# Inverting the unit-triangular chunk matrices: where the transposed blocks of each level are made

**Profile.** How to read it: one execution, slowest core, us unless ns; L and a number is a source line. 1 busy time by engine, 2 the same in 40 slices (tenths; PEclk the granted TensorE clock), 3 DMA queues, 4 the chain that set the end, 5 groups by cost and what they waited for, 6 DMA issues and landing times.

```text
span 1987.8 us, 44255 instructions
## 1 busy us (share of the span) xinstructions
PE 1702.6 (86%) x17970; PEld 962.9 (48%) x17970; DVE 835.2 (42%) x1522; ACT 638.2 (32%) x1218; POOL 242.3 (12%) x270
## 2 busy tenths in 40 slices
PE   5998895987778777897889779999998797799996
PEld 2444543544444444444655664354446655663452
DVE  1567524111111112376655753151357647543331
ACT  3414611000000000335534535252245426523442
POOL 0002211111111111005112100000002103000001
PEclk8998996999999999998999799999998999999998
DMA  9759015999999999611000003110211000013101
GB/s 359 262 190 301 1 50 222 367 422 425 425 425 424 424 424 422 256 65 42 4 3 2 3 4 126 43 43 32 80 43 34 4 2 2 4 65 105 43 1 42
DMA packets 75099, 307.76 MB, mean 155 GB/s; under 512 B 10908, under 2 KB 22300, under 8 KB 57888
## 3 DMA queue, kind: packets, MB, share of 16 engines
q1 hardware_dynamic: 63280, 291.98, 37.4%
q0 software_dynamic: 5360, 9.33, 1.3%
q10 hardware_dynamic: 6272, 3.81, 0.7%
HBM read 301.01 MB, written 16.52 MB: 160 GB/s over the span
## 4 chain that ended last, share of the span: by engine, by line
PE 73%; DVE 10%; another core or an unknown queue 6%; ACT 5%; issue 4%; ACTq 1%; DMA 1%; DVEq 0%; POOL 0%; POOLq 0%
PE bank L522 12%; PE bank L2323 12%; PE bank L2339 6%; PE bank L1066 6%; PE bank L572 4%; PE bank L2161 3%; PE bank L2245 3%; PE bank L1037 2%; PE bank L565 2%; PE bank L538 2%; DVE arena L1645 1%; PE bank L2185 1%; PE bank L2173 1%; ACT arena L1078 1%
## 5 line engine op out<-in xcount | busy, mean ns | idle before, releaser
L522 PE MATMUL bank<-hT,arena 128*128 128x512 f32 (+1 forms) x640 | 287.2, 604 | 3.8 <-ACTq L1079 2.4
L2323 PE MATMUL bank<-arena 128*64 128x256 f32 x1792 | 214.5, 396 | 68.4 <-remote 68.4
L2323 PEld LDWEIGHTS bank<-arena 128*64 128x64 f32 x1792 | 133.9, 142 | 159.1 <-issue 108.6
L522 PEld LDWEIGHTS bank<-hT,arena 128*128 128x128 f32 (+1 forms) x640 | 122.4, 193 | 161.4 <-issue 156.9
L2929 DVE COPY arena<-bank 128x256 f32<-128x256 f32 x32 | 13.6, 425 | 329.6 <-PE bank L2331 329.6
L2339 PE MATMUL bank<-arena 128*64 128x512 f32 x448 | 104.0, 607 | 16.3 <-remote 16.3
L2583 ACT ACTIVATE arena<-bank 128x512 f32<-128x512 f32 x32 | 19.1, 597 | 292.8 <-PE bank L2339 292.8
L1078 ACT ACTIVATE arena<-bank 128x512 f32<-128x512 f32 (+2 forms) x124 | 73.2, 590 | 117.4 <-PE bank L522 79.0
L1066 PE MATMUL bank<-arena 128*128 128x512 f32 x256 | 110.4, 593 | 0.0
L572 PE MATMUL bank<-hT,arena 128*128 128x512 f32 x224 | 106.7, 615 | 2.2 <-remote 2.2
L554 PE MATMUL bank<-arena 64*64 64x64 f32 x3200 | 75.8, 237 | 32.8 <-DVE arena L1645 15.0
(11 more groups left out here) (454 smaller groups left out, 2881.2 us busy)
## 6 DMA issues: line engine op xcount, KB each, us to landing
arena<-w_gate SPq DMA_DIRECT2D x28, 2048.0 KB, 30.5
arena<-w_up SPq DMA_DIRECT2D x28, 2048.0 KB, 21.0
arena<-w_down SPq DMA_DIRECT2D x28, 2048.0 KB, 26.3
arena<-w_ada SPq DMA_DIRECT2D x12, 2048.0 KB, 20.0
arena<-w_in SPq DMA_DIRECT2D x10, 2048.0 KB, 10.1
arena<-w_out SPq DMA_DIRECT2D x6, 2048.0 KB, 8.0
arena<-w_in SPq DMA_DIRECT2D x6, 1536.0 KB, 7.2
hT<-w_up SPq DMA_DIRECT2D x4, 2048.0 KB, 20.9
```

The source lines that it names most:

```text
L522: m = pe.matmul(bank[b][0:w, :], slot2(n)[:, k, c:c + w], hT[:, k, :], start=(k == 0), stop=(k == KD - 1))
L2323: mm = pe.matmul(bank[b][c * CAP:(c + 1) * CAP, 0:FE // 2], XT[j][:, k % 4, k // 4, :], e_slot(e_at(e, i), KD)[:, k, c * (FE // 2):(c + 1) ...
```

**Timings so far.**

- time, median of 3 runs: 1992.57 us (1991.77 to 1993.93)
- the profiled execution: 1989.61 us, span 1987.8 us
- TensorE matmul busy: 1702.6 us, 86% of the span
- VectorE (DVE) / ScalarE (ACT) busy: 835.2 us, 42% / 638.2 us, 32%
- mean granted TensorE clock: 0.957 of full speed
- `across`, L554: 3200 records (two for a matmul), 75.8 us busy
- `back`, L565: 3200 records, 77.6 + 62.7 us in its two largest groups
- `take_over`, L1645: x100, 47.9 us busy, mean 481 ns; VectorE waited 56.5 us for L565 ahead of it
- transposes of levels 1 to 4, L1670 (GDN) / L1799 (RWKV), 128x512: x48 / x32, 711 ns each
- transpose of level 0, L1657 / L1789, 128x512: 711 ns each
- `y_far` copies, L1147, 64x128 or 64x256: x200, 66.3 us busy, mean 331 ns
- a PSUM eviction by ScalarE, 128x512, L1078: mean 590 ns

**Reference program.**

```python
def gated_delta_chunked(q, k, v, g, beta):          # chunks of c = 64 tokens, both directions
    ...
    a_mat = beta[..., :, None] * jnp.einsum('nhcid,nhcjd->nhcij', k, k) * d_strict
    rhs = jnp.concatenate([beta[..., None] * v, (beta * gam)[..., None] * k], axis=-1)
    sol = lax.linalg.triangular_solve(a_mat, rhs, left_side=True, lower=True, unit_diagonal=True)
    u0, w = sol[..., :dv], sol[..., dv:]
    ...
    _, o = lax.scan(step, s0, (w, u0, p_intra, q_g, k_d, g_end))
```

**Patch.** There is no `y_far` any more. Y changes its layout: `Y[half(g), f, s, h]` now holds the transpose of `T[half(f), g, s, h]`, so that `back` finds every block of Y on the partitions where it needs it. Both halves are made from T in each of levels 0 to 4: the blocks for partitions 0 to 63 by TensorE (`turned`, 8 transposes of 64x64 into PSUM, ahead of `across`), fetched by one ScalarE activation (`turned_moved`), and those for partitions 64 to 127 by VectorE (`turn`, two transposes of 64x256 from either half of the partitions). At level 1 `turned` writes into the same banks as `across`, and ScalarE fetches it once `across` is done; at later levels it has banks 4 to 7, and some waits of TensorE move ahead of level 2 for that. At level 0 Y was there without a transpose and T was made by one; now T is made the same way, and Y is made again from T by the two units above. At the last level VectorE transposes T into Bn in the old layout (128x512), once `across` no longer needs Bn, and `take_over` writes into Bn; what uses the inverse reads Bn. ScalarE had one wait for Y, two copies, the wait for `across` and one copy of V in a level and direction, and has now one wait for the transposes, one copy, the wait for `across` and the copy of V.

```diff
+            def turned(d, b, at, T):
+                T = placed(T)
+                for s in range(2):
+                    for h in range(2):
+                        cols = slice(at + (2 * s + h) * CG, at + (2 * s + h + 1) * CG)
+                        for f in range(2):
+                            m = pe.transpose(bank[b + f][half(0), cols], T[half(f), 0, s, h], ident[half(f), half(f)])
+                m.then_inc(sem(f"g_y_done{d}"), 1)
             def back(d, Y, V, last):
...
-                            y = Y[half(g), g, s, h] if f == g else y_far[d][half(g), cols]
-                            v = V[half(g), f, s, h]
+                            y, v = Y[half(g), f, s, h], V[half(g), f, s, h]
...
                     for l in range(1, LEVELS):
                         for d in range(2):
                             t_full[d].wait()
                             if l == 1:
                                 for b in (2 * d, 2 * d + 1):
                                     pe.wait_ge(bank_free[b], 1)
+                            if l == 2 and d == 0:
+                                for n in gam_full:
+                                    n.wait()
+                            if l == 2 and d == 1:
+                                kk_free.wait()
+                            turned(d, 2 * d if l == 1 else 4 + 2 * d, 256 if l == 1 else 0, g_T[d])
                             across(d, g_Bn[d], g_T[d]).then_inc(sem(f"g_v_done{d}"), 1)
                         for d in range(2):
-                            far_full[d].wait(2)
+                            y_full[d].wait(3)
                             v_full[d].wait()
                             back(d, g_Y[d], g_V[d], l == LEVELS - 1).then_inc(sem(f"g_t_done{d}"), 1)
...
-            def changed_half(d, Y, l):
-
-                for g in range(2):
-                    dst, src = y_far[d][half(g)], Y[half(1 - g), 256 * g:256 * g + 256]
-                    if l > 0:
-                        dst, src = renewed(dst, l, 1 - d), renewed(src, l, 1 - d)
-                    act.activation(dst, src, ACT.Copy).then_inc(sem(f"y_far_full{d}"), 1)
+            def turned_moved(d, Y, l):
+
+                b, at = (2 * d, 256) if l == 1 else (4 + 2 * d, 0)
+                dst, src = two(Y[half(0)]), banks[half(0), b:b + 2, at:at + 256]
+                if l > 1:
+                    dst, src = renewed(dst, l - 1, 1 - d), renewed(src, l - 1, 1 - d)
+                act.activation(dst, src, ACT.Copy).then_inc(sem(f"g_y_full{d}"), 1)
...
-                    for d in range(2):
-                        y_full[d].wait()
-                        changed_half(d, g_Y[d], 0)
                     if ht > 0:
                         raw((6, 2)[ht - 1], 2)
                     for l in range(1, LEVELS):
                         for d in range(2):
+                            y_done[d].wait()
+                            if l == 1:
+                                v_done[d].wait()
+                            turned_moved(d, g_Y[d], l)
                             if l > 1:
-                                y_full[d].wait()
-                                changed_half(d, g_Y[d], l - 1)
-                            v_done[d].wait()
+                                v_done[d].wait()
                             if l == 1:
                                 pt_full[d].wait()
                             product_moved(d, g_V[d], l, -1.0)
...
+                def turn(d, Y, T):
+
+                    n_t[d] += 1
+                    dve.wait_ge(sem(f"g_t_full{d}"), n_t[d])
+                    for f in range(2):
+                        dve.transpose(Y[half(1), 256 * f:256 * f + 256], T[half(f), 256:512]).then_inc(sem(f"g_y_full{d}"), 1)
...
                         chain(dve.scalar_tensor_tensor(blocks(g_Y[d]), blocks(g_Y[d]), -1.0, over_blocks(const2("I64")), ALU.mult, ALU.add))
-                        dve.sem_inc(sem(f"g_y_full{d}"), 1)
                         dve.transpose(g_T[d], g_Y[d]).then_inc(sem(f"g_t_full{d}"), 1)
-                        n_t[d] += 1
+                        turn(d, g_Y[d], g_T[d])
                     for d in range(2):
                         chain(dve.tensor_tensor(by_head(g_PT[:, d, ht]), kq, by_head(g_V[d]), ALU.mult))
                         dve.sem_inc(sem(f"g_pt_full{d}"), 1)
                     dve.sem_inc(sem("g_kk_free"), 1)
                     for l in range(1, LEVELS):
                         for d in range(2):
-                            t_done[d].wait()
                             if l < LEVELS - 1:
+                                t_done[d].wait()
                                 take_over(d, g_T[d], l, False).then_inc(sem(f"g_t_full{d}"), 1)
-                                n_t[d] += 1
-                                dve.wait_ge(sem(f"g_t_full{d}"), n_t[d])
-                                dve.transpose(g_Y[d], g_T[d]).then_inc(sem(f"g_y_full{d}"), 1)
+                                turn(d, g_Y[d], g_T[d])
                             else:
-                                take_over(d, g_Y[d], l, True).then_inc(sem(f"g_y_full{d}"), 1)
+                                v_done[d].wait(LEVELS - 1)
+                                chain(dve.transpose(g_Bn[d], g_T[d]))
+                        if l == LEVELS - 1:
+                            for d in range(2):
+                                t_done[d].wait()
+                                take_over(d, g_Bn[d], l, True).then_inc(sem(f"g_y_full{d}"), 1)
...
```

More of the change, by code:

```diff
@@ L645, in gdn_chunks @@
                     for d in range(2):
-                        y_full[d].wait(LEVELS)
+                        y_full[d].wait()
                         o = pieces(bank[2 * d])
@@ L770, in rwkv_chunks @@
                             t_full[d].wait()
+                            if l == 2 and d == 0 and ct == 1:
+                                k_free.wait()
+                            if l == 2 and d == 0 and ct == 0:
+                                pe.wait_ge(sem("r_k_free"), 2)
+                            turned(d, 2 * d if l == 1 else 4 + 2 * d, 256 if l == 1 else 0, r_bt[:, ct, d])
                             across(d, r_Bn[d], r_bt[:, ct, d]).then_inc(sem(f"g_v_done{d}"), 1)
                         for d in range(2):
-                            far_full[d].wait(2)
+                            y_full[d].wait(3)
                             v_full[d].wait()
                             back(d, r_kmt[:, ct, d], r_kr[:, ct, d, 0], l == LEVELS - 1).then_inc(sem(f"g_t_done{d}"), 1)
[L776 to L779, removed]
                     for d in range(2):
-                        y_full[d].wait(LEVELS)
+                        y_full[d].wait()
                         o = pieces(bank[2 * d])
@@ L1207, in act_second @@
                             value_tile(j)
-                v_done, u_done, pt_full, y_full = [[Count(act, sem(f"{n}{d}")) for d in range(2)] for n in
-                                                   ("g_v_done", "g_u_done", "g_pt_full", "g_y_full")]
+                v_done, u_done, pt_full, y_done = [[Count(act, sem(f"{n}{d}")) for d in range(2)] for n in
+                                                   ("g_v_done", "g_u_done", "g_pt_full", "g_y_done")]
                 w_done = Count(act, sem("g_w_done"))
@@ L1284, in act_second @@
                 args_full, k_done, w_done = Count(act, sem("r_args_full")), Count(act, sem("r_k_done")), Count(act, sem("g_w_done"))
-                v_done, u_done, y_full = [[Count(act, sem(f"{n}{d}")) for d in range(2)] for n in ("g_v_done", "g_u_done", "g_y_full")]
+                v_done, u_done, y_done = [[Count(act, sem(f"{n}{d}")) for d in range(2)] for n in ("g_v_done", "g_u_done", "g_y_done")]
                 def decays(ct, d):
@@ L1317, in act_second @@
                         move(d, r_BT[d], bank[d])
-                    for d in range(2):
-                        y_full[d].wait()
-                        changed_half(d, r_kmt[:, ct, d], 0)
                     for l in range(1, LEVELS):
                         for d in range(2):
+                            y_done[d].wait()
+                            if l == 1:
+                                v_done[d].wait()
+                            turned_moved(d, r_kmt[:, ct, d], l)
                             if l > 1:
-                                y_full[d].wait()
-                                changed_half(d, r_kmt[:, ct, d], l - 1)
-                            v_done[d].wait()
+                                v_done[d].wait()
                             product_moved(d, r_kr[:, ct, d, 0], l, 1.0)
@@ L1637, in dve_second @@
                         convolve(i, 0, 5)
-                e_full, gam_full, t_done = [[Count(dve, sem(f"{n}{d}")) for d in range(2)] for n in
-                                            ("g_e_full", "g_gam_full", "g_t_done")]
+                e_full, gam_full, t_done, v_done = [[Count(dve, sem(f"{n}{d}")) for d in range(2)] for n in
```

(17 more changed lines are left out.)

43 lines of the change are left out of this document (15 added, 28 removed).

**Effect.** Change in run time: +1.0%.

The changed kernel takes 2011.75 us (median of 4 runs, 2009.3 to 2015.19) against 1992.17 us before (median of 4 runs, 1987.48 to 1993.93): ratio 1.0103, 95% interval 1.0078 to 1.0129, about 20 us slower. By the interval it is 16 to 26 us. The profiled execution took 2009.44 us, with a span of 2007.6 us and a mean granted TensorE clock of 0.965 (0.957 before).

The account below looks back on a forecast made before the run. A loop of short dependent steps, no engine's busy share, was taken as the bound. Terms of -4, +5 and +6 us sum to +7, less 2 for unseen slack: +5, giving 1997.5 us, range 1986 to 2007.

Parts of the forecast that it names:

- the pair at 0.1 us more than the long one: Six passes limited by VectorE: two short transposes cost 0.1 us more, 0.2 a level for two directions, +5 us.
- The last level was put at 0.1 us a pass: End of all ten passes: VectorE's two extra long transposes at the last level cost about +0.1 us.
- The four passes that should gain: Passes where VectorE has little else to do: four levels each gain about 0.25 us, -4 us.
- the right second loop: Same four passes: take-over, two transposes, other take-over, `turned` and `across`, `back`, some waits; 3.2 us a level.
- the longest chain: Level where VectorE has little else to do: take-over, transpose, two far copies, product copy, `back`; 3.44 us before.
- +5 us to level 1: Level 1 of all ten passes: two fetches of about 0.6 us wait for `across`, partly offset, +0.5 us each.
- Level 0's extra short transposes: Level 0 of the passes: they add nothing where TensorE's projections cover them.

**Why the prediction had the direction and missed the size.**

The prediction said 1997.5 us, 5 us slower, in a range of 1986 to 2007. Measured was 2011.75 us, 20 us slower (ratio 1.0103, 1.0078 to 1.0129).

**The main cause: VectorE's pairs of short transposes, which don't overlap with what stands around them.** In levels 1 to 4 one VectorE transpose of 128x512 for each direction became two of 64x256. The prediction put the pair at 0.1 us more than the long one; it is 0.3 us more. In GDN's first pass, where VectorE has no idle time, take-overs of the two directions were 1.10 us apart before and are 1.40 us apart after, and a level went from 3.63 to 4.32 us where the prediction had added 0.2. With that extra alone put into the kernel before (one more VectorE transpose of 64x128, 0.31 us, into a spare tile, ahead of each of the old ones) the kernel took 2005.09 us, ratio 1.0071 (1.0051 to 1.0091): 14 us (10 to 18 by the interval) of the 20, with nothing changed on TensorE or ScalarE. The ten passes of the inversion took 173.9 us before, 196.5 after and 190.2 with the extra alone.

**Where the size of the term went wrong.** I scaled the duration down with the columns and took durations as spacings: 0.8 us for the pair against 0.72. The starts say 0.94 against 0.63. The Trainium skill, in "VectorE: DVE Perf Modes", section "The TRN2 errata — SBUF-src ops pay a fixed extra latency per instruction", says that a VectorE instruction that reads SBUF pays a fixed cost whatever its size. The trace agrees: 711 ns for 512 columns and 441 ns for 256 make, by my estimate, 1.05 ns a column and 0.17 us fixed. A second instruction alone is mild: with each long transpose of before issued as two of 128x256 the kernel took 1993.99 us, ratio 1.0016 (0.9996 to 1.0036), since those start 0.37 us apart and the next instruction 0.32 us later. The larger part is the lost overlap: two of 64x256 hold VectorE for 0.94 us, two of 128x256 for 0.69 us. In one kernel with both forms (without TensorE's transposes and their fetch, VectorE's pairs as 128x256 in GDN and as 64x256 within one half in RWKV; 2006.05 us, ratio 1.0068), the 64-partition ones stayed at 0.95 us even when read and written on the same half, so crossing halves inside an instruction isn't the reason, nor are the semaphore increments, which both forms had. Nor is it the half itself: elsewhere in the changed kernel two copies on the same 64 partitions, 0.17 us long, start 0.09 us apart, while from partitions 0 to 63 to partitions 64 to 127 it is 0.19 us. And the same subtraction on 64 partitions, 0.55 us long, ahead of the same 128-partition instruction, lets it start after 0.47 us when it begins at partition 0 and after 0.59 us when it begins at 64, in 12 pairs of each. Instructions lost their overlap where the first partition changed from one to the next, and the short transposes, which write from partition 64 among instructions that begin at 0, change it every time.

**The last level was put at 0.1 us a pass and costs more.** There VectorE makes two more transposes of 128x512. I took them to hide behind TensorE's last level. In passes where VectorE comes late from side work they lie on the path: 1.74 us from the end of that work to the last take-overs with them, 0.34 us without. Leaving them out gave 2008.85 us, ratio 1.0071 (1.0049 to 1.0093), 3 to 6 us less than the changed kernel; its ten passes are 7.3 us shorter, 0.7 us each, while the stretches between them grew by 5.9 us. With the 14 us above that is 17 to 20 us, the loss within the measurement, if costs found in two different kernels may be added.

**The four passes that should gain lost.** The prediction had found the right second loop (take-over, two short transposes, the other take-over, TensorE's transposes and `across`, `back`) and put it at 3.2 us against 3.44 us before, a gain of 4 us over the four passes. Its own terms (0.44, 0.8, 0.44, 0.8 and 0.7 us) are 3.2 us without the waits of 0.1 to 0.15 us that it names, so that much of the gain was gone before anything was measured. Measured, the second GDN pass went from 15.79 to 17.95 us; its levels last 3.54 us at best (977.42 to 980.96), since the pair of transposes is 0.94 and not 0.8 us and the waits come on top, and are longer where TensorE stops in the midst, for 0.88 us in this one and 1.07 us in the next. The four passes together went from 65.5 to 72.0 us: +6.5 instead of -4. Taking steps off the longest chain helps only up to the next loop, and that one was within 0.1 us of the old level.

**Where the forecast cost didn't show.** The prediction gave +5 us to level 1, for the fetches that wait there. With TensorE's transposes and ScalarE's fetches left out of the changed kernel the time stayed at 2012.3 us, ratio 1.0103 (1.0072 to 1.0135), and two kinds of pass where VectorE has no idle time, GDN's third and RWKV's first, kept their length to 0.04 us. TensorE's clock was lower in some stretches of that run: GDN's first passes ran at 0.86 and 0.82 where the changed kernel had 1.00, and took 4.7 us more together. Three of the four passes where VectorE isn't the limit were 1.0 to 1.7 us shorter. So by my estimate those fetches and transposes may cost up to some 5 us, which this run can't separate. Level 0's extra short transposes, which I had taken to be covered by TensorE's projections, are: without them 2012.88 us, ratio 1.0101.

**Behind VectorE stands a second limit.** With one of the two short transposes left out, VectorE was busy for 43 us less, and 5.5 us came back (2006.21 us, ratio 1.0077, 1.0052 to 1.0101). The ten passes got 11.4 us shorter, and the stretches between them 7.2 us longer. GDN's third pass kept its length, and the chain there ran through TensorE, with a stop of 1.1 us inside a run of matmuls. Hence the causes don't simply add: 14 us from VectorE's time is what it costs in the kernel before, not what a relief in the changed one would bring. The way to have it all, every block turned by TensorE with plain matmuls, took 2053.16 us, ratio 1.0312: 73.6 us of such stops in the ten passes, 12 us in the kernels before and after.

The stops fall ahead of matmuls that wait for nothing, and they go with the fetch of TensorE's code. The Trainium skill, in "Runtime: NRT & Kernel Launch", section "Instruction fetch mechanics", says that code comes in blocks of 16 KiB, or 256 instructions, and that crossing a block is mostly hidden. The changed kernel's page agrees on the size: 142 packets of an instruction queue for 2.33 MB, 16.4 KB each. It is 135 packets in the kernel before and 160 with every block turned by plain matmuls, so the queue follows TensorE's instructions. In the stretches that hold the passes, all 17 stops of over 0.35 us in the changed kernel, all 15 in the kernel before and all 61 in the one with every block turned by plain matmuls ended 1.18 to 1.60 us after such a packet had landed, a window that covers about a tenth of the time there. The packets never came closer than 3.2 us. So the traces tie the stops to the fetch. In the kernels before and after it is mostly hidden (15 stops for 64 packets and 17 for 68); where small matmuls follow each other densely it is not (61 for 86, and the 73.6 us). What ties them is their place in time; no run changed the fetch alone. Nor does the count of instructions alone decide: the kernel that mixed transposes and plain matmuls has nearly as many, spread over longer passes (291.4 us against 234.6), and no such idle time in them.

Why a change of the first partition should prevent the overlap, no run explains.

**What to carry to other kernels.**

Work out what VectorE costs from the starts of consecutive instructions, not from their durations; and where VectorE sets the pace, mind on which partition consecutive instructions begin: one that begins elsewhere than its neighbours overlapped with none of them here. One 128x512 transpose held VectorE for 0.63 us, two of 64x256 written from partition 64 held it for 0.94, though they turn half as many elements. When a change shortens the longest chain of a loop, work out the other loops through the same engine to the same 0.1 us, with the new occupancy in them. An engine relieved, or work moved to TensorE in small matmuls, brings only the distance to the next limit, here the supply of TensorE's instructions.

**What the runs showed of the hardware.**

- VectorE's fp32 transposes of 128x256 start 0.37 us apart, each lasting 0.40 to 0.45 us; those of 64x256 last 0.44 us and start 0.47 us apart (both written from partition 64, one read from partition 0 and one from 64). A predicated copy after a 128-partition transpose lasted 0.39 us, after a 64-partition one 0.42 to 0.43 us.
- VectorE, no wait between two instructions: copies of 64x24, 0.17 us long, start 0.09 us apart on the same half of the partitions and 0.19 us apart from one half to the other. A 64x384 instruction of 0.55 us lets a 128x192 one start after 0.47 us when it begins at partition 0, after 0.59 us when it begins at partition 64.
- TensorE, 64x64 blocks: 16 plain matmuls that go round the four quarters take 0.5 to 0.7 us in the chain. 8 in transpose mode mixed one by one with 8 plain ones take 1.92 us, 80 ns a record; this kernel took 2130.18 us, ratio 1.0687. Keep the two modes in runs of their own: 8 transposes in a run and then `across` take 0.34 to 0.41 us and 0.62 us.
- TensorE's stops of over 0.35 us without a wait, 93 in the stretches with the passes of three kernels (before, changed, every block turned by plain matmuls), all ended 1.18 to 1.60 us after a 16 KiB packet of the instruction queue q8 had landed; such packets were at least 3.2 us apart.
